# The last two experts' results kept in SBUF, with the last two experts in the common order

## The edit

The result of expert 30 is kept in SBUF too, and so is its 0/1 matrix: both in `extra`, the slot that held expert 6's weights. Both matrices are made the same way, that of 31 at expert 24 and that of 30 at expert 26. Experts 30 and 31 now run in the common order, on TensorE and in the weight queue; the scale matmuls move behind the transpose of expert 31's hidden rows. Expert 30's scatter is gone, and the read of the scattered rows waits for experts 28 and 29. Each token tile gets the products of both kept results.

```diff
+STAYS = (EXPERTS - 2, EXPERTS - 1)
+TURNED_AT = {PICKS_AT: EXPERTS - 1, PICKS_AT + 2: EXPERTS - 2}
...
+        last_y = {EXPERTS - 1: arena_b[:, 9728:10240], EXPERTS - 2: extra[:, NT * P:NT * P + SL]}
...
+            sp.wait_ge(gu_mm, in_slot_before(EXPERTS - 1)[-1] + 1)
+            gate_up_of(EXPERTS - 1)
             sp.wait_ge(down_mm, in_slot_before(EXPERTS - 2)[-1] + 1)
             down_of(EXPERTS - 2)
-            sp.wait_ge(gu_mm, in_slot_before(EXPERTS - 1)[-1] + 1)
-            gate_up_of(EXPERTS - 1)
             sp.wait_ge(down_mm, in_slot_before(EXPERTS - 1)[-1] + 1)
             down_of(EXPERTS - 1)
...
-            sp.wait_ge(y_out[0], 8 * EXPERTS)
+            sp.wait_ge(y_out[0], 8 * EXPERTS - 16)
             sp.wait_ge(y_out[1], 8 * EXPERTS - 16)
             for t in range(NT):
                 sp.dma_start(got[t], both_rows[t]).then_inc(got_in[t], 16)
...
-                    if n < EXPERTS - 1:
+                    if n not in STAYS:
                         result_rows_out(n, p_, row_out[:, n:n + 1])
...
             for n in range(EXPERTS):
                 s, p_, pair = e_slot(n), n % 2, (n // 2) % 2
-                if n == EXPERTS - 1:
-
-                    pe.wait_ge(hid_done, n)
-                    hidden_T(1 - p_)
-                    finish(n - 1)
-                    final_scale()
...
-                if 1 <= n < EXPERTS - 1:
+                if n >= 1:
                     finish(n - 1)
-                if n == PICKS_AT:
-                    picks_of_last()
+                if n in TURNED_AT:
+                    picks_of_last(TURNED_AT[n], (n - PICKS_AT) // 2)
             pe.wait_ge(hid_done, EXPERTS)
             hidden_T((EXPERTS - 1) % 2)
+            final_scale()
             finish(EXPERTS - 1)
             pe.wait_ge(gfin_ready, 2)
...
-            def last_rows(t, first, last_):
-
-                for half in range(2):
+            def last_rows(n, t, first, last_, halves=(0, 1)):
+
+                for half in halves:
                     part_ = slice(BLK * half, BLK * half + BLK)
-                    pe.matmul(sum_bank(t, half)[:, :], from_last[part_, t, :], last_y[part_, :], start=first, stop=last_)
-
+                    ins = pe.matmul(sum_bank(t, half)[:, :], from_last[n][part_, t, :], last_y[n][part_, :], start=first, stop=last_)
+                return ins
+
+            pe.wait_ge(last_ready, 2)
+            pe.wait_ge(y_ev, EXPERTS - 1)
+            for t in range(3):
+                last_rows(EXPERTS - 2, t, True, False)
+            pe.wait_ge(y_ev, EXPERTS)
+            for t in range(3):
+                last_rows(EXPERTS - 1, t, False, False)
             pe.wait_ge(x1_back, 16 * 2)
-            pe.wait_ge(last_ready, 1)
-            pe.wait_ge(y_ev, EXPERTS)
-            for t in range(4):
-                if t == PE_RESIDUAL:
-                    sum_rows(t, (x[:, t, :],), True, False)
-                last_rows(t, t != PE_RESIDUAL, False)
+            sum_rows(PE_RESIDUAL, (x[:, PE_RESIDUAL, :],), True, False)
+            for n in STAYS:
+                last_rows(n, PE_RESIDUAL, False, False)
             for t in range(3):
                 pe.wait_ge(x2_dve, t + 1)
                 sum_rows(t, (got[t][:, 0, :],), False, True)
             t = NT - 1
             pe.wait_ge(out_ready, 2)
             sum_rows(t, (x[:, t, :],), True, False)
-            part_ = slice(0, BLK)
-            pe.matmul(sum_bank(t, 0)[:, :], from_last[part_, t, :], last_y[part_, :], start=False, stop=False)
-            part_ = slice(BLK, 2 * BLK)
-            pe.matmul(sum_bank(t, 1)[:, :], from_last[part_, t, :], last_y[part_, :], start=False, stop=True).then_inc(x2_mm, 1)
+            for n in STAYS:
+                last_rows(n, t, False, False, (0,))
+            last_rows(EXPERTS - 2, t, False, False, (1,))
+            last_rows(EXPERTS - 1, t, False, True, (1,)).then_inc(x2_mm, 1)
             pe.wait_ge(x2_dve, 4)
             sum_rows(3, (got[3][:, 0, :],), False, True)
```

More of the change, by code:

```diff
@@ L289, in layer @@
         hid = sgate
-        last_y = arena_b[:, 9728:10240]
-        pick_last = arena_b[:, 5376:5376 + NT * P].rearrange("p (t n) -> p t n", t=NT)
-        from_last = rt[:, 1440:1440 + NT * P].rearrange("p (t n) -> p t n", t=NT)
+        extra = sb("extra", [P, (KT + EXTRA_UP) * DE])
+        tiles_of = lambda r: r.rearrange("p (t n) -> p t n", t=NT)
+        last_y = {EXPERTS - 1: arena_b[:, 9728:10240], EXPERTS - 2: extra[:, NT * P:NT * P + SL]}
+        pick_last = {EXPERTS - 1: tiles_of(arena_b[:, 5376:5376 + NT * P]),
+                     EXPERTS - 2: tiles_of(extra[:, NT * P + SL:2 * NT * P + SL])}
+        from_last = {EXPERTS - 1: tiles_of(rt[:, 1440:1440 + NT * P]), EXPERTS - 2: tiles_of(extra[:, 0:NT * P])}
         hidT = arena_b[:, 3072:3328].rearrange("p (b c s) -> p b c s", b=2, c=2)
@@ L305, in layer @@
         ov_tab = sb("ov_tab", [P, OVB + 1], I32)
-        extra = sb("extra", [P, (KT + EXTRA_UP) * DE])
         last_up = arena_b[:, 9728:10240].rearrange("p (k n) -> p k n", n=DE)
@@ L720, in _ @@
                         down_weights(ov_slot(j), dv[ex].rearrange("e p h n -> (e p) h n"))
-                sp.wait_ge(y_out[0], count * 32 + 8 * EXPERTS)
+                sp.wait_ge(y_out[0], count * 32 + (8 * EXPERTS - 16))
                 for t in range(NT):
@@ L1134, in _ @@
             act.activation(xeT[:, 0, 4:8, :], bank[1][:, :].rearrange("p (k s) -> p k s", k=4), ACT.Copy).then_inc(xe_ready, 1)
-            for n in range(EXPERTS - 1):
+            for n in range(EXPERTS):
                 silu(n, n % 2)
@@ L1138, in _ @@
                     hidden_evacuate(n - 1, (n - 1) % 2)
-                if n == PICKS_AT:
-                    act.wait_ge(table_mm, 2)
+                if n in TURNED_AT:
+                    act.wait_ge(table_mm, 2 + (n - PICKS_AT) // 2)
                     act.wait_ge(routed, 1)
-                    act.activation(from_last[:, 0:3, :], bank[4][:, P:4 * P].rearrange("p (t n) -> p t n", t=3), ACT.Copy)
-                    act.activation(from_last[:, 3:NT, :], bank[5][:, P:3 * P].rearrange("p (t n) -> p t n", t=2),
+                    to = from_last[TURNED_AT[n]]
+                    act.activation(to[:, 0:3, :], bank[4][:, P:4 * P].rearrange("p (t n) -> p t n", t=3), ACT.Copy)
+                    act.activation(to[:, 3:NT, :], bank[5][:, P:3 * P].rearrange("p (t n) -> p t n", t=2),
                                    ACT.Copy).then_inc(last_ready, 1)
-            hidden_evacuate(EXPERTS - 2, EXPERTS % 2)
+            hidden_evacuate(EXPERTS - 1, 1)
             act.wait_ge(gfin_mm, 1)
@@ L1148, in _ @@
                 act.activation(g_fin[:, SL * half:SL * half + SL], bank[half][:, :], ACT.Copy).then_inc(gfin_ready, 1)
-            silu(EXPERTS - 1, 1)
-            hidden_evacuate(EXPERTS - 1, 1)
             act.wait_ge(routed, 1)
@@ L1617, in finish, with picks_of_last @@
                 down(s, n % 2)
-            def picks_of_last():
-                pe.wait_ge(picked, 3)
+            def picks_of_last(n, turn):
+                pe.wait_ge(picked, 3 + turn)
                 for t in range(NT):
                     to = P * (1 + t % 3)
-                    last = pe.transpose(bank[4 + t // 3][:, to:to + P], pick_last[:, t, :], ident)
+                    last = pe.transpose(bank[4 + t // 3][:, to:to + P], pick_last[n][:, t, :], ident)
                 last.then_inc(table_mm, 1)
@@ L1650, in _ @@
                     out_table()
-                if 1 <= n < EXPERTS - 1:
-                    if n == PICKS_AT + 1:
-                        pe.wait_ge(last_ready, 1)
+                if n >= 1:
+                    if n - 1 in TURNED_AT:
+                        pe.wait_ge(last_ready, 1 + (n - 1 - PICKS_AT) // 2)
                     pe.wait_ge(hid_done, n)
@@ L1709, in sum_rows @@
                         ins.then_inc(x2_mm, 1)
-            def last_rows(t, first, last_):
-                for half in range(2):
+            def last_rows(n, t, first, last_, halves=(0, 1)):
+                for half in halves:
                     part_ = slice(BLK * half, BLK * half + BLK)
-                    pe.matmul(sum_bank(t, half)[:, :], from_last[part_, t, :], last_y[part_, :], start=first, stop=last_)
-            pe.wait_ge(x1_back, 16 * 2)
-            pe.wait_ge(last_ready, 1)
-            pe.wait_ge(y_ev, EXPERTS)
-            for t in range(4):
-                if t == PE_RESIDUAL:
-                    sum_rows(t, (x[:, t, :],), True, False)
-                last_rows(t, t != PE_RESIDUAL, False)
+                    ins = pe.matmul(sum_bank(t, half)[:, :], from_last[n][part_, t, :], last_y[n][part_, :], start=first, stop=last_)
[7 more added lines that the diff above has]
+                last_rows(EXPERTS - 1, t, False, False)
+            pe.wait_ge(x1_back, 16 * 2)
+            sum_rows(PE_RESIDUAL, (x[:, PE_RESIDUAL, :],), True, False)
+            for n in STAYS:
+                last_rows(n, PE_RESIDUAL, False, False)
```

(24 more changed lines are left out.)

## The program it belongs to

```python
def hier_moe(xn, w_rg, b_rg, w_re, b_re, w1, w3, w2):
    ...
    def expert_step(acc, inp):
        w1e, w3e, w2e, ge = inp
        hid = jax.nn.silu(t @ w1e) * (t @ w3e)
        return acc + ge[:, None] * (hid @ w2e), None
    acc, _ = lax.scan(expert_step, jnp.zeros_like(t), (w1, w3, w2, gates.T))

    x = x + g2 * hier_moe(xn, w_rg, b_rg, w_re, b_re, w1, w3, w2)
    ...
y_prompt = rmsnorm(xp, final_norm_g)
y_sample = rmsnorm(xs, final_norm_g)
```

## The kernel as it stood

| what | value |
|---|---|
| median of 3 runs | 656.14 us (654.13 to 656.92) |
| profiled execution | 655.16 us, span 652.7 us |
| granted TensorE clock, mean | 0.983 |
| TensorE matmul busy | 595.6 us (91% of the span) |
| VectorE / ScalarE / GpSimd busy | 50% / 24% / 24% |
| DMA rate, slices 23 to 37 of 40 | 381 to 422 GB/s |
| DMA rate, slices 38 to 40 | 402, 346, 175 GB/s |

### One profiled run, no edit

How to read it: one execution, slowest core, us unless ns; L and a number is a source line. 1 busy time by engine, 2 the same in 40 slices (tenths; PEclk the granted TensorE clock), 3 DMA queues, 4 the chain that set the end, 5 groups by cost and what they waited for, 6 DMA issues and landing times.

```text
span 652.7 us, 9020 instructions
## 1 busy us (share of the span) xinstructions
PE 595.6 (91%) x3679; PEld 424.8 (65%) x3679; DVE 323.7 (50%) x650; ACT 154.0 (24%) x298; POOL 154.7 (24%) x125
## 2 busy tenths in 40 slices
PE   3799999999999999999999798999999878887875
PEld 3569999988888876744788696555555434444421
DVE  1443117816070326736977864455456655254347
ACT  5234532113223213346221111101101000100123
POOL 0041642333432300013620111222212211111200
PEclk9989999999999999999999889999999998899999
DMA  7985640753303059987961989999999999999984
GB/s 268 386 320 194 219 162 1 264 193 124 113 17 130 0 176 372 382 296 273 340 215 75 390 316 381 416 419 417 420 418 415 421 419 414 422 419 416 402 346 175
DMA packets 53452, 188.42 MB, mean 289 GB/s; under 512 B 6000, under 2 KB 6184, under 8 KB 42272
## 3 DMA queue, kind: packets, MB, share of 16 engines
q1 hardware_dynamic: 45176, 166.33, 65.5%
q0 software_dynamic: 7264, 18.86, 7.7%
q10 hardware_dynamic: 968, 2.63, 1.1%
HBM read 172.28 MB, written 21.79 MB: 297 GB/s over the span
## 4 chain that ended last, share of the span: by engine, by line
PE 72%; DMA 16%; DVE 6%; SPq 2%; ACT 2%; issue 1%; DVEq 0%; POOLq 0%; ACTq 0%
DMA ring<-in_w_up_e 12%; PE bank L1227 12%; PE bank L1228 11%; PE bank L1229 11%; PE bank L1581 10%; PE bank L1601 5%; PE bank L1443 3%; PE bank L1186 3%; SPq L564 2%; PE bank L1203 2%; PE bank L1526 2%; PE bank L1573 2%; DMA arena_cd<-expert_in_rows,idx 1%; PE bank L1463 1%; PE bank L1281 1%; PE bank L1706 1%
## 5 line engine op out<-in xcount | busy, mean ns | idle before, releaser
L1581 PE MATMUL bank<-ring,arena_ab 128*64 128x256 f32 x336 | 78.1, 386 | 12.4 <-DMA ring<-in_w_up_e 12.0
L753 POOL TENSOR_TENSOR w_lo<-ring,w_hi 128x1024 fp32r<-128x1024 f32 x25 | 61.3, 2453 | 109.8 <-ACT w_hi L940 109.8
L1585 PE MATMUL bank<-ring,arena_ab 128*64 128x256 f32 x336 | 78.1, 386 | 0.0
L1581 PEld LDWEIGHTS bank<-ring,arena_ab 128*64 128x64 f32 x336 | 45.9, 139 | 45.7 <-DMA ring<-in_w_up_e 18.0
L1751 DVE TENSOR_TENSOR arena_ab<-arena_ab,bank 64x256 f32<-64x256 f32 x32 | 19.4, 607 | 104.8 <-ACT arena_ab L1123 104.7
L1227 PE MATMUL bank<-arena_ab_r,w_hi 128*128 128x320 f32 x192 | 61.6, 321 | 3.7 <-DVE xn_lo L1751 3.6
L1227 PE MATMUL bank<-w_hi,arena_ab_r 128*128 128x512 f32 x160 | 63.3, 396 | 0.0
L1228 PE MATMUL bank<-w_lo,arena_ab_r 128*128 128x512 f32 x160 | 62.9, 393 | 0.0
L1229 PE MATMUL bank<-w_hi,xn_lo 128*128 128x512 f32 x160 | 62.8, 392 | 0.0
L861 POOL DMA_INDIRECT expert_out_rows<-arena_ab,row_out x31 | 31.5, 1016 | 129.7 <-DVE arena_ab L1751 123.9
L1228 PE MATMUL bank<-xn_lo,w_hi 128*128 128x320 f32 x192 | 59.4, 310 | 0.0
(11 more groups left out here) (319 smaller groups left out, 1111.6 us busy)
## 6 DMA issues: line engine op xcount, KB each, us to landing
ring<-in_w_ada SPq DMA_DIRECT2D x11, 2048.0 KB, 12.6
ring<-in_w_down_e SPq DMA_DIRECT2D x21, 1024.0 KB, 23.9
ring<-in_w_gate_e SPq DMA_DIRECT2D x21, 1024.0 KB, 21.0
ring<-in_w_up_e SPq DMA_DIRECT2D x21, 1024.0 KB, 23.9
ring<-in_w_in SPq DMA_DIRECT2D x6, 2048.0 KB, 8.4
arena_ab<-in_w_down_e SPq DMA_DIRECT2D x15, 512.0 KB, 24.8
expert_out_rows<-ring SPq DMA_DIRECT2D x1, 5120.0 KB, 21.8
x<-in_w_gate_e SPq DMA_DIRECT2D x5, 1024.0 KB, 25.9
```

The lines of the kernel that those rows point to most:

```text
L753: pool.tensor_tensor(as_piece(w_lo[p_ % 2], p_), piece_of(w, p_), as_piece(w_hi[p_ % 2], p_), ALU.subtract).then_inc(w_lo_ready, 1)
L1581: pe.matmul(bank[2 + p_][0:BLK, 0:DE], lhs, w_gate(s)[:, kt, :], start=(kt == 0), stop=(kt == KT - 1))
L1585: last = pe.matmul(bank[2 + p_][BLK:2 * BLK, 0:DE], lhs, up_rows(s, kt), start=(kt == 0), stop=(kt == KT - 1))
```

## Measured

New time over old: 1.005, so close to no change.

| | median | runs | range |
|---|---|---|---|
| before | 654.68 us | 10 | 653.33 to 657.9 |
| changed | 659.05 us | 10 | 657.72 to 662.24 |

The changed kernel is slower by 0.5%: ratio 1.005, 95% interval 1.0031 to 1.0069. In a second set of runs it was 1.0048 (1.003 to 1.0066). The profiled execution took 659.09 us, with a span of 657.3 us against 652.7.

What follows compares the result with a forecast made beforehand. The prediction took the weight stream to bound up to about 617 us, then the scatter, read-back and sum chain. First sum of read rows +2.2 and last tile's products +0.95 gave +3.1 us: 659.3 us, range 656.4 to 661.2.

Steps and rivals of the forecast that it cites:

- TensorE could not use the earlier read of the scattered rows: At the end: the read waits for expert 29's rows alone, yet TensorE is still busy with its own fixed work.
- The size of what the read gained: At the read of the scattered rows: VectorE's first sum could be ready 2 to 3 us sooner.
- The start of the products: Gate and up of 31 start near 612.6, down of 31 ends near 623.4, kept-result products start near 624.1 us.
- The block of products and the residual sum: TensorE's block from 624.84 to about 630.6 us grows by 3.8 us with two experts and four tiles.
- The first sum of read rows: On TensorE behind the block of products: it moves from 631.43 to 633.6 us, +2.2.
- The last tile's second set of products: Near the end on TensorE: the second expert's products for the last tile lie on the path, +0.95 us.
- The step that failed: From the first sum of read rows on, VectorE, ScalarE and TensorE follow each other as before.
- The sum of +3.1 us: Whole end: +2.2 at the first sum of read rows and +0.95 for the last tile, just under half a per cent.
- The way to a slower outcome: Gate and up of 31, or TensorE before the products, a microsecond later: 660.7 us; chance of slower 0.46.
- the second set of 0/1 matrices costs nothing: Some ten experts before the end: the second set of picks runs under the saturated weight stream, at no cost.
- a change within 0.5%: Whole kernel: the outcome called same, chance 0.49.
- a loss above it: Whole kernel: slower by over 0.5%, chance 0.46.

## Review

### Why the time came out near the prediction, and what it missed

The change made the kernel 0.5% slower, and the main cause is the work that keeping expert 30's result gives to TensorE: the products that spread it to the tokens. With those products left out and all else as changed, the kernel took 656.06 us, 1.0008 of before (0.998 to 1.0036), against 1.005 with them, and the fall of the clock told below is in the traces of both; with as many products added to the kernel before and nothing else changed it took 660.98 us, 1.0064 of before (1.0038 to 1.0091). The last two experts' order is not the main cause: with both results kept and the old order put back the kernel still took 658.43 us, 1.0044 of before (1.0023 to 1.0065), and by the traces the order is worth 0.9 us.

Point by point:

- The forecast that TensorE could not use the earlier read of the scattered rows was right. The read was issued at 619.31 instead of 622.36 us, VectorE had the first tile's sum at 630.2, and TensorE reached it at 633.5, after 24 records of products (5.42 us), a residual sum (1.91) and 8 more records of products (1.92) in its fixed order. In the kernel before, the wait for the read rows had room for one expert's products, not for two: TensorE came to it with 0.77 us to spare in one trace and less than 0.1 in the other.
- The size of what the read gained was off. The prediction had VectorE's first sum 2 to 3 us sooner; it began 1.2 us sooner (0.9 to 1.6 when each trace is counted from down of expert 29). The first tile took 8.4 us from issue to VectorE's sum instead of 6.5 (5.7 in the second trace of the kernel before). The last of the residual rows was still on its way in both kernels when the read was issued, landing near 624.9, 5.6 us after the issue here and 2.5 before; that this held the first tile up is argued, not shown by a run. As TensorE was the last to arrive, this mis-sized term cost the forecast nothing.
- The start of the products was right: gate and up of 31 were put at 612.6 and began at 613.03 (the prediction's own 615.56 less 2.5 gives 613.06), down of 31 was to end at 623.4 and ended at 623.52, the products were to start at 624.1 and started at 624.29.
- The block of products and the residual sum was to grow by 3.8 us; it grew by 3.4, from 5.82 (before, and with the second products left out) to 9.25 us, as the second expert's products added 2.57 us for the first three tiles and 0.86 for the fourth where 2.85 and 0.95 were reckoned. The first sum of read rows was to come 2.2 us later than before: 2.1 by the first pair of traces, and 1.65 to 2.46 when each trace is counted from down of expert 29. The parts add up to that: 3.4 more work, less 0.9 to 1.0 by which the block starts sooner, less the 0.77 or 0.1 to spare. It starts sooner because the changed kernel waits for the residual rows only behind the first three tiles' products; before, the block waited for them, 1.79 us.
- The last tile's second set of products was put at 0.95 us and cost 0.8: at full clock the stretch behind the first sum was 18.19 us with it and 17.39 without.
- The step that failed is that from the first sum on the engines would follow each other as before, with the last tile's products as the only added time. In both traced executions of the changed kernel the granted clock fell to half after TensorE's idle stretch ahead of tile 2's sum, that of the third token tile's read rows. That sum took 3.6 us instead of 1.98, and the stretch behind the first sum 19.8 us instead of 18.19. With ten small matmuls put into the idle stretch the clock stayed up in the trace, and the kernel took 657.5 us, 1.0028 of before. But with the old order put back the clock stayed up without such matmuls, so what makes it fall is open. The sum of +3.1 us held no term for it.
- The way to a slower outcome was added up wrong: a microsecond on top of 659.3 us gives 660.3, not 660.7. That the second set of 0/1 matrices costs nothing was not priced by a run. The DMA rate of 381 to 422 GB/s ahead of the end holds from slice 25 on, as slice 24 had 316; no step here rests on that.

So the forecast of 659.3 us lies by the measured 659.05 partly by luck. It stood on a median of before of 656.14 us, from three runs; ten gave 654.68, so its base was 1.5 us too high. From median to median the change cost 4.4 us, or 0.67%, where the sum said 3.1, and the two errors nearly cancel. By the ratio it cost 0.5%, or 3.3 us; by the traces, from down of expert 29 to VectorE's last scalings, 4.1 to 4.8. The mechanism on TensorE held; the clock's term was left out. The forecast called a change within 0.5% slightly more likely than a loss above it; the ratio lies on that border.

### What to carry to other kernels

Here the last piece of a slow path (scatter to DRAM, read back) was moved to an engine with a fixed program order, and that pays only while the engine is early. Before counting the wait that goes, count the work that comes and see when the receiving engine is free: here it had at most 0.77 us to spare and was given 3.4 us. An experiment that puts the new work alone into the old kernel prices it at once. And read the granted clock behind every idle stretch of TensorE near the end: here a fall cost 1.6 to 1.7 us. Take a second trace before building on it, as two kernels with the same idle stretch of 3.58 us differed in it.

### What the runs showed of the hardware

The granted clock after TensorE's idle stretch ahead of tile 2's sum was not the same from case to case: it stayed at 1.00 after 2.90 and 2.85 us in the kernel before and after 3.58 us with the old order put back, and fell to 0.50 after 2.90 us with the second products left out and after 3.58 us in the changed kernel (both traces) and with the products made twice in the kernel before. Each fall lasted some 3 us and made a tile's sum, two float32 matmuls of 128 x 512, take 3.0 to 3.7 us instead of 1.98.
